# Six blocks of an output projection begun beside the last head's scan

**Trace summary.** One profiled execution on the slowest core, in us unless ns is written; L12 is line 12 of the kernel. 1 busy time (PEld: TensorE's weight loads), 2 busy tenths in 40 slices (PEclk: granted clock), 3 DMA queues, 4 the chain that ended last, 5 costly groups with the idle time before them and its releaser, 6 DMA issues. The chain is left out here.

```text
span 1675.4 us, 28571 instructions; the slowest of 8 cores (1649.7 to 1675.4 us)
## 1 busy us (share of the span) xinstructions
PE 1151.6 (69%) x8002; PEld 646.9 (39%) x8126; DVE 959.5 (57%) x1957; ACT 757.9 (45%) x1547; POOL 296.4 (18%) x382
## 2 busy tenths in 40 slices
PE   2472928667663588778778667777778777756995
PEld 0231503233331345445445344444444444532442
DVE  0139591256675366567567566676676666553554
ACT  0022220233226376567477466565576566431332
POOL 2001111100000132121121031131131132310333
PEclk9786959878876699899889989988989889556998
DMA  9940515924420401121021121111111202903343
GB/s 148 147 62 14 59 24 103 124 52 77 60 51 0 89 15 29 28 65 29 16 65 29 26 55 29 41 40 29 49 42 32 66 2 41 202 14 128 128 150 124
DMA packets 56682, 104.24 MB, mean 62 GB/s; under 512 B 29720, under 2 KB 39384, under 8 KB 51928
## 3 DMA queue, kind: packets, MB, share of 16 engines
q0 software_dynamic: 23872, 58.86, 22.3%
q1 hardware_dynamic: 32664, 43.56, 9.1%
HBM read 139.97 MB, written 21.28 MB: 96 GB/s over the span
## 5 line engine op out<-in xcount | busy, mean ns | idle before, releaser
L400 PE MATMUL ps<-xT,wsl 128*128 128x512 bf16 (+2 forms) x2898 | 629.5, 364 | 103.7 <-DMA xT<-xt 38.5
L400 PEld LDWEIGHTS ps<-xT,wsl 128*128 128x128 bf16 x3008 | 269.0, 105 | 322.9 <-issue 166.1
L535 DVE SCALAR_TENSOR_TENSOR acc<-pre,pv_sb,acc 128x512 f32<-128x512 f32 x240 | 191.4, 797 | 26.9 <-POOL pre L576 10.7
L1557 ACT CAST Qb<-ps 128x512 bf16<-128x512 f32 x192 | 112.0, 583 | 119.6 <-PE ps L1411 118.3
L1083 DVE SCALAR_TENSOR_TENSOR mixT<-ubuf,pvh,mixT 128x1024 f32<-128x1024 f32 x120 | 153.7, 1281 | 0.2
L1751 PE MATMUL ps<-xT,mixT 128*128 128x512 bf16 x564 | 125.7, 383 | 4.3 <-PEq L1202 3.7
L1584 ACT ACTIVATE ubf<-ps,btk 128x128 bf16<-128x128 f32 x136 | 49.9, 367 | 161.8 <-PE ps L1499 161.4
L1634 DVE TENSOR_TENSOR Yb<-ps,Yb 128x512 bf16<-128x512 f32 x128 | 87.9, 687 | 60.0 <-PE ps L1429 54.4
L1670 DVE SCALAR_TENSOR_TENSOR Sb<-Sf,glb,ps 128x128 bf16<-128x128 f32 x120 | 41.2, 343 | 103.7 <-PE ps L1513 81.5
L386 POOL DMA_DIRECT2D wsl<-w x61 | 35.0, 574 | 341.9 <-PE ps L400 263.6
L1553 ACT CAST Pb<-ps 128x512 bf16<-128x512 f32 x160 | 94.9, 593 | 0.2 <-PE ps L1418 0.2
(11 more groups left out here) (280 smaller groups left out, 2025.8 us busy)
## 6 DMA issues: line engine op xcount, KB each, us to landing
wsl<-w POOLq DMA_DIRECT2D x61, 512.0 KB, 7.1
xr<-xown SPq DMA_DIRECT2D x9, 1024.0 KB, 8.5
y<-yo SPq DMA_DIRECT2D x9, 1024.0 KB, 5.2
Ss<-sdelta SPq DMA_DIRECT2D x8, 1024.0 KB, 5.0
odelta_s<-Ss SPq DMA_DIRECT2D x8, 1024.0 KB, 4.5
xT<-w_out POOLq DMA_DIRECT2D x16, 512.0 KB, 14.4
xT<-xt POOLq DMA_DIRECT2D x3, 2048.0 KB, 59.8
kvc<-ck POOLq DMA_DIRECT2D x8, 512.0 KB, 7.3
```

The source lines that it names most:

```text
L400: m = e.matmul(out=ps[bank][:, 0:n], lhsT=wt[:, k, :], rhs=xT[:, k, c0:c0 + n], start=k == 0, stop=k == 15)
L535: e.scalar_tensor_tensor(out=acc[n % 2][:], in0=pre[n % 2][:, t_:t_ + 512], scalar=qw, in1=acc[n % 2][:], op0=ALU.mult, op1=ALU.add).then_inc(
L1557: e.copy(out=Qb[k % 2][:], in_=v3(ps[1][:, 0:512])).then_inc(s_aa.sem, s_aa.up("Q", G, k))
```

**Starting point.**

| what | value |
|---|---|
| time, median of 3 runs | 1677.61 us (1676.44 to 1717.97) |
| profiled execution: its own time | 1677.16 us |
| profiled execution: span of the slowest core | 1675.4 us (cores 1649.7 to 1675.4) |
| TensorE busy | 1151.6 us (69%) |
| VectorE busy | 959.5 us (57%) |
| ScalarE busy | 757.9 us (45%) |
| GpSimd busy | 296.4 us (18%) |
| output projection's matmuls, line 1751 | 125.7 us busy, 4.3 us idle before them |

**Reference program.**

```python
out_conv = (jax.nn.silu(hc) * jax.nn.silu(conv_gate)).astype(dt)      # 512 channels
...
def step(s, xs):                          # a chunk of the gated delta rule
    u0_c, w_c, aqk_c, qd_c, kd_c, gl_c = xs
    u = u0_c - jnp.einsum("bhck,bhkv->bhcv", w_c, s)
    o = jnp.einsum("bhck,bhkv->bhcv", qd_c, s) + jnp.einsum("bhij,bhjv->bhiv", aqk_c, u)
    s = s * gl_c + jnp.einsum("bhck,bhcv->bhkv", kd_c, u)
    return s, o
...
mixed = jnp.concatenate([out_conv, out_dn, out_mem], axis=-1)         # 2048 channels
h = jnp.einsum("ble,ed->bld", mixed, w_out)
y = layer_norm(DEEPNORM_ALPHA * x + h, ln_g, ln_b)
```

**Modification.** The list's last 26 rounds are interleaved with 24 new rounds `wo`. Each does three or four of the 15 parts that are ready (all but part 11) for one of the blocks 0 to 5, into the banks 0, 1, 2, 6, 7 and 3, which the last rounds leave free. The output phase then adds only part 11 to these six blocks and computes the other 30 as before, in a new order of banks (`OB`).

```diff
-    return out + [(x, 7, 2) for x in ("rms", "rs", "tr")] + b_hops(7, 3) + [(x, 7, 3) for x in ("rms", "rs", "tr")]
+
+    last = [(x, 7, 2) for x in ("rms", "rs", "tr")] + b_hops(7, 3) + [(x, 7, 3) for x in ("rms", "rs", "tr")]
+    return out + spread(last, [("wo", n, q) for n in range(6) for q in range(4)])
...
+OB = [0, 1, 2, 6, 7, 3, 4, 5]
+WO_K = [k for k in range(16) if k != 11]
...
-                    if x == "ptr":
+                    if x == "wo":
+                        n, q = r[1:]
+                        if q == 0:
+                            free(OB[n])
+                        for k in WO_K[4 * q:4 * q + 4]:
+                            e.wait_ge(s_wo[k].sem, s_wo[k].at())
+                            e.matmul(out=ps[OB[n]][:, 0:512], lhsT=mixT[:, k, 128 * (n // 4):128 * (n // 4) + 128], rhs=wo[:, k, 512 * (n % 4):512 * (n % 4) + 512], start=k == 0, stop=False)
+
+                    elif x == "ptr":
...
+                e.wait_ge(s_wo[11].sem, s_wo[11].at())
                 for ti in range(9):
                     for nb in range(4):
                         n = 4 * ti + nb
                         if n >= 8:
                             e.wait_ge(s_od.sem, s_od.at("yp", *divmod(n - 8, 4)))
-                        for k in range(16):
-                            if n == 0:
-                                e.wait_ge(s_wo[k].sem, s_wo[k].at())
-                            m = e.matmul(out=ps[n % 8][:, 0:512], lhsT=mixT[:, k, 128 * ti:128 * ti + 128], rhs=wo[:, k, 512 * nb:512 * nb + 512], start=k == 0, stop=k == 15)
+
+                        for k in range(16) if n >= 6 else [11]:
+                            m = e.matmul(out=ps[OB[n % 8]][:, 0:512], lhsT=mixT[:, k, 128 * ti:128 * ti + 128], rhs=wo[:, k, 512 * nb:512 * nb + 512], start=k == 0, stop=k == (15 if n >= 6 else 11))
                         m.then_inc(s_op.sem, s_op.up(ti, nb))
```

More of the change, by code:

```diff
@@ L1762, in _ @@
                         e.wait_ge(s_op.sem, s_op.at(ti, nb))
-                        e.scalar_tensor_tensor(out=yp[:, 512 * nb:512 * nb + 512], in0=xr[ti % 2][:, 512 * nb:512 * nb + 512], scalar=ALPHA, in1=ps[(4 * ti + nb) % 8][:, 0:512], op0=ALU.mult, op1=ALU.add).then_inc(s_od.sem, s_od.up("yp", ti, nb))
+                        e.scalar_tensor_tensor(out=yp[:, 512 * nb:512 * nb + 512], in0=xr[ti % 2][:, 512 * nb:512 * nb + 512], scalar=ALPHA, in1=ps[OB[(4 * ti + nb) % 8]][:, 0:512], op0=ALU.mult, op1=ALU.add).then_inc(s_od.sem, s_od.up("yp", ti, nb))
                     e.wait_ge(s_od.sem, s_od.at("yp", ti, 3))
```

**After the run.** Run time went down by 0.69%.

| | before | after |
|---|---|---|
| time, median of 20 runs each | 1678.01 us | 1667.95 us |
| ratio, 95% interval | | 0.9931 [0.9915, 0.9947] |
| profiled execution: its own time, span of its slowest core | 1677.16, 1675.4 us | 1667.21, 1665.5 us (core 2) |
| spans of the other cores | 1649.7 to 1675.3 us | 1645.9 to 1661.0 us |
| output projection's matmuls in the last stage | 125.7 us busy | 106.9 us busy |

The changed kernel is faster by 0.7%, 11.6 us of 1678. (In some executions one half of the chip ran slower; the ratio leaves them out, so it is not quite the quotient of the medians.) The cores reach the last scan up to 27 us apart before and 15 us after, for reasons that lie ahead of the change. So all that follows is counted on each core from one event that the change doesn't touch: the last state update (`aq`) in front of the interleaved rounds, that of the scan's 12th step.

The account below looks back on a forecast made before the run. The prediction took TensorE to bound the output stage before the change, and the residual-tile loop to end last after it. 12 us off less 4 us more scan gave 8 us off 1677.6: 1669.5 us, 8 times in 10 within 1662 to 1678.

Parts of the forecast that it names:

- 12 us off the output stage: Output stage: with 90 of 576 matmuls moved out, it ends an estimated 12 us before the old end.
- The scan's price: Last scan: groups of 0.86 us in every gap, the one before the state update 0.48 us; 4 us more estimated.
- The clock: Last scan: with the gaps filled, TensorE's granted clock rises from 0.50 after the first hop or two.
- the way to lose: Clock at 0.50 through the scan: chain grows by about 17 us against 12 back, 1682 us; slower by over 2%: 0.02.
- The first wait of TensorE for a bank: Output stage's start: TensorE waits from about 10 us in, first residual tile lands at 11 us; some 2 us lost.
- the loop that was to set the end: Output stage: residual tile fetched after GpSimd finishes the tile two before; 25.6 us for two tiles, 12.8 each, ends last.

**Why the prediction was nearly right, and where it was off.**

The main cause of the gain is that 90 matmuls, 19.3 us at full clock, left a stage that TensorE bounds and ran in the idle time of the last scan: the stage became 14.8 us shorter (145.8 to 131.0), the way to it 3.3 us longer. With the same 90 done in the scan and again in the stage, the kernel took 1678.6 us, a ratio to the kernel before of 1.0005; with the 90 behind the scan instead of between its steps, 1685.9 us, a ratio of 1.0052. Neither the clock nor the new order of blocks and banks brings the gain.

The forecast was 1669.5 us, made of 12 us off the output stage and 4 us added to the scan; 1667.95 was measured. By the ratio the gain is 11.6 us where 8 were forecast, so the forecast was less close than the two times look.

- The scan's price was an estimate of 4 us, for gaps that are somewhat too short for their group. From the 12th step's state update to the stage's first matmul 3.3 us were measured, but only a part has the forecast's reason. The four scan steps pay 0.8 us on core 2 (18.5 to 19.3 us) and 1.6 on core 3, whose clock rose 2 us later. The rest, the sample step and the last normalization, grew from 13.0 us to 15.3 on seven cores and to 13.7 on core 3. Core 3 kept the clock at 1.00 there; on the seven it fell to 0.50 within the sample step, and a group of four took 1.87 us in place of 1.02. Windows of this part (start:end, us, busy and count per engine, granted clock, DMA share, GB/s) and one group in it, core 2 and then core 3 of the changed kernel:

```profile
1513.70:1529.10 15.40, 14.46 (x75) 5.93 (x75) 5.81 (x13) 2.72 (x14) 1.04 (x1) 0.89 0.11 44
1503.20:1516.90 13.70, 12.83 (x74) 5.36 (x74) 5.81 (x13) 2.72 (x14) 1.04 (x1) 1.00 0.12 46
```

```profile
1516.13 1.87 PE L1368 MATMUL ps<-xT,mixT 128*128 128x512 bf16 x4
...
1505.62 1.02 PE L1368 MATMUL ps<-xT,mixT 128*128 128x512 bf16 x4
```

  In the five profiled kernels whose scan is filled, this part took 15.3 us on the 25 cores where the clock fell in it and 13.7 on the 15 where it didn't. So on the seven 1.6 us of the price are a fall of the clock that the forecast didn't have, and that the total came near 4 is partly luck.
- The clock: the prediction had it rise after a hop or two, and named as the way to lose that it stays at 0.50. On core 0 it was 0.50 for the first 5 us, 0.58 for 3.2 more and 1.00 from then on, but for one stretch of 3.7 us at 0.54 around the start of the sample step. A scan at 0.50 throughout was seen in no run.
- The first wait of TensorE for a bank, 2 us, for want of the first residual tile: it is 1.7 to 4.3 us, 3.1 in the mean. With the residual tiles issued ahead of the 2 MB of LayerNorm weights and a third buffer for them, the wait is gone and the kernel takes 1657.2 us, a ratio of 0.9891.
- One step failed, the loop that was to set the end. A residual tile is fetched only behind GpSimd's add of the tile two before, and this was to come last, 12 us ahead of the old end. It set the end clearly on two of the eight cores alone: there the last multiplication (VectorE's last step of the LayerNorm) ended 15.2 and 16.1 us behind TensorE's last matmul, on the other six 9.7 to 10.0, and 9.7 is the least in any run. On the two the size was right, 12.3 and 11.5 us ahead of the old mean; on the six TensorE's last block came last or within 0.3 us of it, and the mean of all eight is 14.6 us ahead (136.2 to 121.6 us into the stage). The loop's length had been taken from one tile on one core, 13.9 us from GpSimd's start to the landing. In the changed kernel it was 14.4 us for the last tile on core 2 (1618.93 to 1633.34) and 12.3 on core 0:

```profile
1621.22 4.55 POOL L1752 TENSOR_TENSOR yo<-yp,lngb_sb 128x2048 f32<-128x2048 f32 x1 [7.42 <-DVE yp L1793]
...
1626.27 0.39 SPq L1737 DMA_DIRECT2D xr<-xown  x1
...
1633.53 2.48 DVE L1776 SCALAR_TENSOR_TENSOR yp<-xr,ps 128x512 f32<-128x512 f32 x4 [0.71 <-DMA xr<-xown]
```

  The difference is the transfer, 9.4 us from issue to landing on core 2 (1623.98 to 1633.34) and 7.3 on core 0; why it differs stays open. With a third buffer for the residual tiles, so that none waits for GpSimd, the stage is 6 us shorter on the two cores, yet the time is 1666.9 us, not to be told from the change's own.

So the account of the eight cores' means, from the state update to the end, is: 19.3 us moved; 1.4 more from a clock that is higher at the stage's start (145.8 to 144.4 us of stage, taken from the kernel with the work done twice); less 3.3 up to the stage's first matmul; less 3.7 at the first residual tile; less 2.3 in the loop and around it: 11.4 us, where 180.0 us became 168.4. The split between the last two is from one profiled execution per kernel, and the order in which the edits are made moves it: with the residual tiles first and two buffers the stage is 125.7 us, with both edits 125.0.

That the third buffer and the earlier residual tiles bring nothing to the kernel before (a ratio of 0.9999) shows that these waits are costs of the change: as long as TensorE took 30 us for its first eight blocks (128 matmuls, 30.24 us on core 0), a residual tile 11 us into the stage was in time.

**What to carry to other kernels.**

A serial chain's idle time on an engine can take work from a later stage which that engine bounds, if the pieces are about as long as the gaps: groups of 0.7 to 0.9 us in gaps of 0.5 to 1.0 cost 0.7 to 1.6 us over four steps. No other size of group was run. Look at the clock within the filled stretch too: a fall in it cost 1.6 us on seven of the eight cores. The gain is cut where the shortened stage meets the transfers that its old length had hidden, so look at what the engine will wait for when it comes there earlier, and issue that transfer first: here that edit alone took another 5.3 us off the stage (131.0 to 125.7), where earlier loads had brought nothing ahead of the change. When a kernel is slowest over several cores that start the stage at different times, count each from an event that the change doesn't touch.

**What the runs showed of the hardware.**

The granted clock rose and fell within a few us, both ways, inside the scan. On core 2 of the changed kernel (windows: start:end, us, busy and count of TensorE, its weight loads, VectorE, ScalarE and GpSimd, granted clock, DMA share, GB/s):

```profile
1499.40:1502.90 3.50, 3.45 (x13) 1.56 (x14) 1.10 (x2) 0.00 (x0) 0.00 (x0) 0.56 0.00 0
1502.90:1515.70 12.80, 11.14 (x57) 5.01 (x56) 5.41 (x19) 1.47 (x4) 0.00 (x0) 1.00 0.00 1
1515.70:1519.80 4.10, 4.07 (x27) 2.08 (x28) 0.35 (x1) 0.37 (x1) 0.00 (x0) 0.58 0.07 18
1519.80:1529.70 9.90, 9.72 (x45) 3.47 (x43) 4.79 (x10) 2.35 (x13) 1.04 (x1) 1.00 0.20 83
```

It was mostly at 1.2 GHz for 4.1 us behind a stretch in which TensorE was busy 11.14 of 12.80 us; the idle time in that stretch came at its end, in gaps of up to 0.76 us. I had not expected it to fall for gaps as short as these. Nor do the gaps alone decide it: on core 3 the same three of 0.35, 0.48 and 0.76 us stood in the same places, and the clock stayed at 1.00. At the output stage's start it differs from core to core for the same program: with the work done twice TensorE's last matmul ended at 124.5 us on four cores, whose clock was 1.00 for all of its work there, and at 125.9 to 126.2 on the other four, of which core 4 spent the first 4 us at 0.59.

A wait can cost more than its own length. In the changed kernel the clock was at 0.50 again behind the wait for the first residual tile on the four cores where it was longest (3.55 to 4.31 us), as on core 4:

```profile
1532.40:1536.70 4.30, 0.01 (x1) 0.02 (x1) 0.82 (x2) 0.00 (x0) 0.00 (x0) 0.89 0.90 352
1536.70:1542.60 5.90, 5.89 (x14) 2.09 (x15) 4.57 (x8) 3.49 (x4) 0.00 (x0) 0.50 0.05 19
```

The Trainium skill, in TensorE: Matmul & The Clock Gate, Part 1, states a third, lower rate of 1.95 GHz for a whole die once three of its cores run dense matmuls. The trace of the profiled execution doesn't agree: with every core in the output stage by its own timeline, core 0's 69 matmuls of 512 columns from 1540 to 1555 took 14.89 us, 0.216 each, at a granted clock of 1.00, which is 2.4 GHz.
